# Mixture-of-experts stage: three small expert jobs interleaved with three of five big ones, piece by piece

## The edit

The eight jobs are now two single big jobs followed by three pairs. In a pair, the pieces of a big and a small job alternate two at a time, in the DMA order and in TensorE's order: two pieces of the big one, then two of the small one. The big job of a pair has `PJ` for gate and up of every unit, the small one `SB`; before, either alternated between them. The small job's down product is summed in `OB`, and it has buffers of its own for its tokens, hidden values, output and `put` (`xs`, `hbs`, `hs`, `ys`, `puts`), and its own picks. Its output goes back by float32 matmuls on two row groups through `TP[1]` and `TP[2]`, after the scatter of the big job. The loops over pairs are unrolled.

```diff
-JOB_RANK = [0, 1, 4, 2, 5, 3, 6, 7]
-EARLY = NRAW + HI_AHEAD // 2
+JOB_RANK = [0, 4, 5, 1, 6, 2, 7, 3]
+SINGLES = BIGS - SMALLS
+PAIR = 2 * JOB
+PAIR0 = SINGLES * JOB
+OVER0 = PAIR0 + SMALLS * PAIR
...
+            picks = sb("picks", [P, 2, SLOTS], F32R, scope=moe)
+            pickws = sb("pickws", [P, 2, P], scope=moe)
             xs = outb[:, 0:2, :].rearrange("p a b -> p (a b)")
-            hs = sg[:, 256:512]
+            sgs, hbs, hs, puts = (outb[:, i, :] for i in range(2, 6))
+            ys = outb[:, 6:8, :].rearrange("p a b -> p (a b)")
...
+        def big_at(b, p):
+
+            if b < SINGLES:
+                return JOB * b + p
+            return PAIR0 + PAIR * (b - SINGLES) + 4 * (p // 2) + p % 2
+
+        def small_at(t, p):
+
+            return PAIR0 + PAIR * t + 4 * (p // 2) + 2 + p % 2
+
+        def landing(at):
+
+            return ((MOE0 + at) // NRAW + 1) * 16
...
-            def big_loads(b, e, q0, q1, after_small=None):
-
-                for q, (kind, n, half) in list(enumerate(job_order()))[q0:q1]:
-                    if q < NRAW and after_small is not None:
-                        sp.wait_ge(piece_used, after_small * JOB + (JOB - NRAW + q + 1))
-                    else:
-                        sp.wait_ge(lo_done, b * HJOB + 2 * (MOE0 + q - NRAW + 1))
-                    expert_piece(q % NRAW, expert_source(e, kind, n, half))
-
-            def small_loads(t, b, e):
-
-                for q, (kind, n, half) in enumerate(job_order()):
-                    if q < NRAW:
-                        sp.wait_ge(lo_done, b * HJOB + 2 * (MOE0 + JOB + q - NRAW + 1))
-                    else:
-                        sp.wait_ge(piece_used, t * JOB + (q - NRAW + 1))
-                    expert_piece(q % NRAW, expert_source(e, kind, n, half))
-
             def expert(i):
                 return sp.value_load(tab[0:1, bass.ds(i, 1)], min_val=0, max_val=NE - 1)
 
-            big_loads(0, 0, 0, EARLY)
+            def wait_free(at):
+
+                before = at - NRAW
+                if before < PAIR0:
+                    sp.wait_ge(lo_done, 2 * (MOE0 + before + 1))
+                    return
+                t, place = divmod(before - PAIR0, PAIR)
+                p = 2 * (place // 4) + place % 2
+                if place % 4 < 2:
+                    sp.wait_ge(lo_done, 2 * (MOE0 + PAIR0 + JOB * t + p + 1))
+                else:
+                    sp.wait_ge(piece_used, JOB * t + p + 1)
+
+            def single_loads(b, e, q0, q1):
+                for p, (kind, n, half) in list(enumerate(job_order()))[q0:q1]:
+                    wait_free(big_at(b, p))
+                    expert_piece(p % NRAW, expert_source(e, kind, n, half))
+
+            def pair_loads(t, big_e, small_e):
+                for k in range(JOB // 2):
+                    for i in range(2):
+                        kind, n, half = job_order()[2 * k + i]
+                        wait_free(big_at(SINGLES + t, 2 * k + i))
+                        expert_piece((4 * k + i) % NRAW, expert_source(big_e, kind, n, half))
+                    for i in range(2):
+                        kind, n, half = job_order()[2 * k + i]
+                        wait_free(small_at(t, 2 * k + i))
+                        expert_piece((4 * k + 2 + i) % NRAW, expert_source(small_e, kind, n, half))
+
+            single_loads(0, 0, 0, JOB)
             sp.wait_ge(table_ready, 1)
-            with sp.Fori(0, SMALLS) as t:
-                big_loads(t, expert(t * 2), EARLY, JOB)
-                small_loads(t, t, expert(t * 2 + 1))
-                big_loads(t + 1, expert(t * 2 + 2), 0, EARLY, after_small=t)
-            big_loads(SMALLS, expert(2 * SMALLS), EARLY, JOB)
-            big_loads(SMALLS + 1, expert(2 * SMALLS + 1), 0, JOB)
+            single_loads(1, expert(1), 0, JOB)
+            for t in range(SMALLS):
+                pair_loads(t, expert(SINGLES + 2 * t), expert(SINGLES + 2 * t + 1))
...
-            with pe.Fori(0, SMALLS) as t:
-                big(t * 2, t, "small")
-                small(t * 2 + 1, t)
-            big(2 * SMALLS, SMALLS, "big")
-            big(2 * SMALLS + 1, SMALLS + 1, "none")
+            for b in range(SINGLES):
+                single(b)
+            for t in range(SMALLS):
+                pair(t)
+            pe.wait_ge(ys_done, SMALLS)
             for r in range(4):
-                scatter(NE, r, SPREAD[r])
+                scatter(BIGS - 1, r, SPREAD[r])
+            for r in range(2):
+                scatter_small(SMALLS - 1, r)
             pe.wait_ge(table_ready, 1)
             over = pe.value_load(tab[0:1, T_COUNT:T_COUNT + 1], min_val=0, max_val=MAX_OVER)
```

More of the change, by code:

```diff
@@ L720, in big @@
                 act.wait_ge(half_used, b * HJOB + (HJOB - 4))
-                hT_part(UNITS - 1)
+                hT_part(b, UNITS - 1)
                 used()
[L723 to L726, removed]
+                if o is None:
+                    xg_part(b + 1)
+                    if b == SINGLES - 1:
+                        xs_part(0)
                 used(3)
-                act.wait_ge(half_used, b * HJOB + HJOB)
@@ L763, in small @@
-                for i in range(2, HI_AHEAD):
-                    split_expert(J + 1, t + 1, i)
+                act.activation(ys, OB[:, :], ACT.Copy).then_inc(ys_done, 1)
+                used(2)
             act.preload_act_table_set("silu_and_others")
@@ L777, in _ @@
                 with act.If(o < over):
-                    big(o + NE, o + BIGS, False)
+                    single(o + BIGS, o)
             act.preload_act_table_set("natural_log_exp_and_others")
@@ L1258, in big, with next_picks @@
-            def big(J, b, ahead, after=None, e=None, start=None):
+            def next_picks(b):
+                dve.wait_ge(xg_psum, b + 1)
+                dve.wait_ge(put_psum, b + 1)
+                if b < SINGLES - 1:
+                    build_pick(posj, combj, b + 1)
+                else:
+                    t = b + 1 - SINGLES
+                    build_pick(posj, combj, SINGLES + 2 * t)
+                    if t:
+                        dve.wait_ge(xs_psum, t)
+                    build_picks(SINGLES + 2 * t + 1)
@@ L1259, in big, with single @@
+            def single(b, over=False, e=None, start=None):
                 q = 0
@@ L1296, in big @@
                     used()
-                    if n == 2 and main:
-                        put_part(J)
-                    if n == 4 and main and after != "none":
-                        next_pick(J, SLOTS if after == "small" else P)
+                    if n == 2 and not over:
+                        put_part(b)
+                    if n == 4 and not over:
+                        next_picks(b)
                     used()
                     if adding:
-                        add_scatter(J, 2)
+                        add_scatter(b - 1, 2)
@@ L1323, in big @@
-                if not main:
-                    for r in range(4):
-                        add_scatter(J + 1, r, SPREAD[r])
-            def small(J, t):
-                for n in range(UNITS):
-                    if n == 1:
-                        for r in range(4):
-                            add_scatter(J, r)
-                    if n == 3:
-                        put_part(J)
-                    if n == 4:
-                        next_pick(J, P)
+                y_part(b)
+                if over:
+                    for r in range(4):
+                        add_scatter(b, r, SPREAD[r])
@@ L1351, in _ @@
+                hT_part(b, UNITS - 1)
+                if t < SMALLS - 1:
+                    xg_part(b + 1)
+                used(2)
+                y_part(b)
+                used(2)
             dve.nop().then_inc(hm_done, 1)
             dve.nop().then_inc(hT_lo_done, 1)
-            dve.nop().then_inc(y_lo_done, 1)
-            dve.nop().then_inc(put_lo_done, 1)
-            dve.nop().then_inc(sc_add, 1)
             xg_part(0)
-            with dve.Fori(0, SMALLS) as t:
-                big(t * 2, t, False, "small")
-                small(t * 2 + 1, t)
@@ L1360, in _ @@
-            big(2 * SMALLS, SMALLS, True, "big")
-            big(2 * SMALLS + 1, SMALLS + 1, False, "none")
+            for b in range(SINGLES):
+                single(b)
+            for t in range(SMALLS):
+                pair(t)
             for r in range(4):
-                add_scatter(NE, r, SPREAD[r])
+                add_scatter(BIGS - 1, r, SPREAD[r])
+            for r in range(2):
+                add_small(SMALLS - 1, r)
             over = dve.value_load(tab[0:1, T_COUNT:T_COUNT + 1], min_val=0, max_val=MAX_OVER)
@@ L1674, in put_transpose, with scatter @@
+            def put_transpose(small=False):
                 for tt in range(2):
                     ins = pe.transpose(OB[:, P * tt:P * tt + P], pickw[:, tt, :], ident)
+                if small:
+                    for tt in range(2):
```

(43 more changed lines are left out.)

417 lines of the change are left out of this document (204 added, 213 removed).

## The computation

```python
def swiglu(h, wg, wu, wd):
    return (jax.nn.silu(h @ wg) * (h @ wu)) @ wd

def moe_ffn(h, router, wg, wu, wd):
    logits = jnp.einsum('bld,de->ble', h, router).astype(jnp.float32)
    top_v, top_i = lax.top_k(logits, TOP_K)
    w = jax.nn.softmax(top_v, axis=-1)
    comb = jnp.sum(jax.nn.one_hot(top_i, N_EXPERTS, dtype=jnp.float32) * w[..., None], axis=-2)
    comb = comb.astype(h.dtype)
    y = jnp.zeros_like(h)
    for e in range(N_EXPERTS):
        y = y + comb[..., e:e + 1] * swiglu(h, wg[e], wu[e], wd[e])
    return y
```

## The kernel as it stood

| | before |
|---|---|
| median of three runs | 1696.61 us |
| profiled execution, its own time | 1693.83 us |
| its span | 1692.0 us |
| TensorE (PE) busy | 1594.1 us, 94% |
| VectorE (DVE) busy | 1064.2 us, 63% |
| ScalarE (ACT) busy | 843.5 us, 50% |
| DMA moved | 450.78 MB, mean 266 GB/s |
| mean granted clock of TensorE | 0.982 |

### One profiled run, no edit

How to read it: one execution, slowest core, us unless ns; L and a number is a source line. 1 busy time by engine, 2 the same in 40 slices (tenths; PEclk the granted TensorE clock), 3 DMA queues, 4 the chain that set the end, 5 groups by cost and what they waited for, 6 DMA issues and landing times.

```text
span 1692.0 us, 26804 instructions
## 1 busy us (share of the span) xinstructions
PE 1594.1 (94%) x10084; PEld 1312.1 (78%) x10084; DVE 1064.2 (63%) x1683; ACT 843.5 (50%) x1240; POOL 1.6 (0%) x10
## 2 busy tenths in 40 slices
PE   8999999999999999799988899988999989999995
PEld 7988999999998889688744688644788536888884
DVE  6677666664576767789400799202896106998984
ACT  6236654444433665377300577102776005787772
POOL 0000000000000000000000000000000000000000
PEclk9999999999999999799999899999999999999998
DMA  8432344455443234289799899799898999998980
GB/s 329 150 125 101 125 150 175 174 169 180 150 153 122 100 120 155 99 342 348 301 421 420 349 355 361 321 421 420 331 370 311 393 421 421 366 370 316 352 342 27
DMA packets 62767, 450.78 MB, mean 266 GB/s; under 512 B 6960, under 2 KB 7088, under 8 KB 8624
## 3 DMA queue, kind: packets, MB, share of 16 engines
q1 hardware_dynamic: 62208, 447.84, 68.3%
q10 hardware_dynamic: 432, 1.23, 0.2%
HBM read 447.99 MB, written 1.05 MB: 265 GB/s over the span
## 4 chain that ended last, share of the span: by engine, by line
PE 80%; DMA 11%; DVE 5%; issue 2%; ACT 1%; DVEq 0%; SPq 0%; ACTq 0%
PE pj L1385 15%; PE pj L1387 15%; PE pj L1386 15%; DMA raw<-m_u 9%; PE tp L1385 4%; PE tp L1387 4%; PE tp L1386 4%; PE s L1385 3%; PE s L1387 3%; PE s L1386 3%; PE pj L1784 3%; DMA raw<-m_g 2%; PE s L1784 2%; DVE w_lo L1250 1%; PE ob L1394 1%
## 5 line engine op out<-in xcount | busy, mean ns | idle before, releaser
L1250 DVE TENSOR_TENSOR w_lo<-raw,w_hi 128x1024 fp32r<-128x1024 f32 x415 | 498.0, 1222 | 68.9 <-ACT w_hi L487 62.4
L487 ACT ACTIVATE w_hi<-raw 128x1024 fp32r<-128x1024 f32 x414 | 433.1, 1059 | 149.7 <-PE s L1387 47.1
L1385 PE MATMUL pj<-x_hi,w_hi 128*128 128x272 f32 x1120 | 333.6, 298 | 2.2 <-DVE x_lo L895 1.1
L1387 PE MATMUL pj<-x_hi,w_lo 128*128 128x272 f32 x1120 | 324.8, 290 | 0.0
L1386 PE MATMUL pj<-x_lo,w_hi 128*128 128x272 f32 x1120 | 323.0, 288 | 0.0
L480 ACT ACTIVATE w_hi<-raw 128x1024 fp32r<-128x1024 f32 (+1 forms) x186 | 192.2, 1041 | 162.0 <-PE pj L1387 162.0
L795 DVE TENSOR_TENSOR w_lo<-raw,w_hi 128x1024 fp32r<-128x1024 f32 (+1 forms) x185 | 223.1, 1207 | 31.2 <-ACT w_hi L480 30.2
L1385 PEld LDWEIGHTS pj<-x_hi,w_hi 128*128 128x128 f32 x1120 | 211.3, 189 | 7.0 <-DVE w_lo L795 2.1
L1386 PEld LDWEIGHTS pj<-x_lo,w_hi 128*128 128x128 f32 x1120 | 211.8, 189 | 0.9
L1387 PEld LDWEIGHTS pj<-x_hi,w_lo 128*128 128x128 f32 x1120 | 211.4, 189 | 0.0
L1385 PE MATMUL pj<-w_hi,xg_hi 128*128 128x512 f32 x320 | 131.7, 411 | 21.2 <-DVE w_lo L1250 8.9
(11 more groups left out here) (297 smaller groups left out, 2372.3 us busy)
## 6 DMA issues: line engine op xcount, KB each, us to landing
raw<-m_g SPq DMA_DIRECT2D x112, 1024.0 KB, 6.3
raw<-m_u SPq DMA_DIRECT2D x112, 1024.0 KB, 6.5
raw<-m_d SPq DMA_DIRECT2D x112, 1024.0 KB, 6.5
raw<-w_in SPq DMA_DIRECT2D x40, 1024.0 KB, 4.8
raw<-f_g SPq DMA_DIRECT2D x11, 1024.0 KB, 4.8
raw<-f_u SPq DMA_DIRECT2D x11, 1024.0 KB, 4.8
raw<-w_out SPq DMA_DIRECT2D x8, 1024.0 KB, 4.8
raw<-f_d SPq DMA_DIRECT2D x8, 1024.0 KB, 4.9
```

The costliest lines, as they stand in the source:

```text
L487: act.activation(ring(w_hi, i, k, c), src, ACT.Copy).then_inc(hi_done, 1)
L1250: dve.tensor_tensor(ring(w_lo, i, k, c), src, ring(w_hi, i, k, c).bitcast(F32), ALU.subtract).then_inc(lo_done, 1)
L1385: pe.matmul(out, l_hi, r_hi, start=first, stop=False)
L1387: return pe.matmul(out, l_lo, r_hi, start=False, stop=last)
```

## Forecast, written ahead of the run

DMA (209 us) and TensorE (215 us) were taken to bound each pair at 218 us; three pairs save 60 us and the end returns 4 us: 1696.6 - 60 + 4 = 1641 us, range 1618 to 1672 us.

## Timing with the edit

New time over old: 1.0552, so slower.

The changed kernel takes 1791.92 us (median of four runs, 1788.17 to 1793.68) against 1697.27 us for the kernel before on the same chip: 1.0552 times as long, 95% interval 1.0531 to 1.0574. The forecast was 1641 us.

A forecast was written before the change was run, and what follows sets the result against it.

The forecast's parts named there:

- Limits of a pair: In each of three pairs: DMA needs 209 us, TensorE 215 us, so a pair takes 218 us, not 238.
- Transition between pairs: Transposes, gathers and scatters of a pair: estimated at 20 us of TensorE time, inside its 215 us.
- Waits for w_lo at the change from a small to a big job: Where a small job hands over to a big one: waits of 8.9 us in all go, inside the pair's sum.
- The end: After the experts: the small scatter after the big one and a second sum into h return about 4 us.
- The way to the other side: Pairs: fixed ScalarE and VectorE order costs 2 us per group of four, 21 groups; 1767 us; chance of slower 0.06.

## Afterwards

### Why the prediction was wrong

**The main cause.** The change made the kernel 94.7 us slower (1791.92 against 1697.27 us) because ScalarE and VectorE do their work in one fixed order, in which copies out of PSUM stand behind splits of weight pieces that have not landed, and because the small job's transposes need the very bank that such a copy has to empty. TensorE waited 74.5 us in the three pairs for `hT_lo` (18 waits, 4.1 us on average) and 26 us for additions into `h`. The loss has two parts of like size. TensorE's waits from the experts on add up to 127.8 us against 68.7 us, 59 us more; and it was busy for 1635.8 us against 1594.1, 41.7 us more for the same matmuls, at a mean granted clock of 0.950 against 0.982. With nothing but that order changed for the transposed values, all else as in the changed kernel, it took 1703.42 us, so that 88.5 of the 94.7 us went, of both parts: TensorE was busy for 1604.7 us. With the additions into `h` and the product `hb` moved ahead too, it took 1684.63 us, 14.0 us less than the kernel before on the same chip (1698.64 us). With the order kept and only the shared bank avoided it took 1729.24 us. Either half of the cause removed takes most of the loss away.

**Step by step.**

- *Limits of a pair.* It was forecast that DMA needs 209 us for a pair and TensorE 215 us, so that the pair would take 218 us instead of 238. The durations of the pieces were right, and the step from them to 218 us failed: it treated ScalarE and VectorE as free, which are busy for only 99 and 121 us of 277, and left out what their order makes TensorE wait for. The pair took 277 to 279 us. Once the evictions stood ahead of the splits, DMA ran at 416 GB/s with a share of 1.01 through the middle of a pair, close to the 421 GB/s of the sum.
- *Transition between pairs.* The forecast gave 20 us to transposes, gathers and scatters and let them overlap with loading but for 3 us. With the order mended a pair still took 232.6 and 235.6 us, 14.6 and 17.6 us above 218: both gathers run in one block in which TensorE frees no slot of `raw`, and DMA falls to 133 GB/s from 1180 to 1200 us. With seven eighths of the gathers' matmuls left out the pairs took 221.8 and 224.5 us and the kernel 1655.29 us. The first block of both gathers had taken 11.7 us, most of it at a granted clock of 0.50, and the 10.8 us of it that were left out came back in full. So the 3 us that the forecast added for what does not overlap were too small by some 11 us for each gather block; the other 4 to 6.5 us of a pair are not assigned.
- *The clock.* The forecast had no term for it, and took its durations from rows at 0.99 to 1.00. The changed kernel's pairs had a mean grant of 0.90 to 0.91, against 0.99 for a big and a small job before. In the second pair TensorE was busy for 239.69 us, against 219.27 us for a big and a small job before and nearly as many matmuls, so an estimated 20 us of a pair went this way. Most of it came back when the waits went: with all evictions ahead of the splits the pairs had 0.97 and 0.96, still below 0.99, and TensorE was busy for 1601.1 us in all.
- *Waits for w_lo at the change from a small to a big job.* They were forecast to go, and went: TensorE has no wait for `w_lo` in the expert jobs of the changed kernel.
- *The end.* It was forecast 4 us longer. From the last down product to the end took 24.7 us before (1667.3 to 1692.0) and 32.0 us after (1759.7 to 1791.7), 7.3 us longer.
- *The way to the other side.* The prediction named this very mechanism as its strongest rival, with 2 us for each of 21 groups of four pieces and 1767 us, and gave slower 6%. The mechanism came, and the kernel took 25 us more than that: TensorE had fewer waits than groups, but longer ones, 18 of 4.1 us for `hT_lo`, and the lower clock on top. The error was to give a low chance to a rival that could have been worked out: the diff has `used(2)` ahead of `hT_part`, a big piece's slot follows a small piece in the ring, so that the next loads go out in bursts of four; in the unit that was looked at, the second piece of the burst was waited for until 10 us after the burst began.

**What stayed off the limit.** With all evictions first TensorE still waited 29.1 us for `hT_lo`. Moving the small transposes to another bank took that wait away and brought others of the same size (TensorE's waits came to 58.0 us against 55.9), and the kernel took 1694.48 us against 1684.63. In the middle of a pair DMA had a share of 1.01 either way, so that waits of TensorE there are covered by loading; what the part of it at the transitions costs is not separated.

**Left open.** A seventh slot of `raw`, an alternation by single pieces, and gathers cut into parts and spread over the last unit were not tried. Nor was a kernel with the changed buffers and banks but the jobs in the old order, so what the new PSUM layout costs apart from the shared bank is not separated. No kernel with complete gathers and a mended transition was measured, so 1684.63 us is the best time of a complete kernel here.

### What to carry to other kernels

When two streams are interleaved to balance DMA against TensorE, the sum of busy times is only the bound: follow each queue that both streams share, and let nothing that may wait for a landing stand ahead of something that TensorE needs soon. Short work that empties a PSUM bank goes first and look-ahead work behind it, as here, where a late copy of 0.6 us held TensorE for 4 us at a time, and moving such copies ahead of two splits gave 88.5 us. Look too at where the ring of buffers meets an undivided block of TensorE work, for there the slots stop coming free, as here for the 11.7 us of two gathers.

### What was not expected of the hardware

TensorE's clock can fall with no wait ahead of it. In the kernel before, 32 gather matmuls of 64 columns run back to back from 821.97 us on, 0.11 us apart, right behind full matmuls. The wide matmuls that follow start 0.43 us apart instead of 0.23 until about 829 us, and the granted clock from 826 to 829 us is 0.52:

```profile
821.97 0.19 PE L1667 MATMUL s<-pick,xt_hi 128*128 128x64 f32 x1
...
825.34 0.28 PE L1668 MATMUL s<-pick,xt_lo 128*128 128x64 f32 x1
825.46 0.76 PE L1385 MATMUL tp<-w_hi,hT_hi 128*128 128x512 f32 x1
826.01 0.63 PE L1386 MATMUL tp<-w_lo,hT_hi 128*128 128x512 f32 x1
826.44 0.63 PE L1387 MATMUL tp<-w_hi,hT_lo 128*128 128x512 f32 x1
...
826.00:829.00 3.00, 3.00 (x9) 2.38 (x8) 0.00 (x0) 0.26 (x1) 0.00 (x0) 0.52 0.44 186
1065.60:1068.60 3.00, 3.00 (x20) 2.67 (x20) 0.00 (x0) 0.60 (x1) 0.00 (x0) 1.00 0.44 186
```

The same block does not always bring it. The two later ones of the same kernel, from 1063.19 and 1301.15 us on, leave the clock at 1.00 (last row above), and so do the 64 gather matmuls of the changed kernel from 946.85 to 953.9 us, which no wait precedes. With all evictions first the clock is 0.55 from 954 to 958 us, behind the same 64. What decides between the two is not shown.

In the changed kernel the next gather comes after a wait of 9.6 us, and its matmuls start 0.21 us apart from the beginning, at a granted clock of 0.50, so that 64 of them hold TensorE for 13.7 us instead of 7.1:

```profile
1200.87 0.66 PE L1961 MATMUL tp<-cst,outb 128*128 128x128 f32 x2 [9.61 <-DVE hT_lo L1360]
1201.18 0.46 PE L1796 MATMUL s<-pick,xt_hi 128*128 128x128 f32 x1
1201.43 0.42 PE L1797 MATMUL s<-pick,xt_lo 128*128 128x128 f32 x1
1201.65 0.41 PE L1796 MATMUL s<-pick,xt_hi 128*128 128x128 f32 x1
```

Both spacings differ by a factor of two, as the clock's two levels, 1.2 and 2.4 GHz, do. The Trainium skill describes in "TensorE: Matmul & The Clock Gate", section "HAM oscillation — how this bites in real kernels", how waits put the clock down so that the next work starts slow; the second fence agrees. The first shows a fall that no such wait precedes.
